# Three extra products of constant tiles per chunk in a recurrent scan on TensorE

### Which function is being tuned?

```python
def step(state, inp):
    w_c, u_c, qd_c, kd_c, qk_c, gl_c = inp
    v_new = u_c - jnp.einsum('bhck,bhkv->bhcv', w_c, state)
    o = jnp.einsum('bhck,bhkv->bhcv', qd_c, state) + jnp.einsum('bhij,bhjv->bhiv', qk_c, v_new)
    state = state * gl_c[..., None, None] + jnp.einsum('bhck,bhcv->bhkv', kd_c, v_new)
    return state, o
...
_, o = lax.scan(step, s0, xs)
```

### What was edited?

Between the products with the state and the wait for `v_new`, TensorE multiplies two constant tiles (the identity and a tile of ones, both 128x128) three times in each chunk. The results go to PSUM bank 6, which nothing reads in this stage.

```diff
                 stage_end(pe, l, S_UW)
 
+                def keep_clock(products):
+
+                    for k in range(products):
+                        mm(PS[:, 6, k % 4 * P:(k % 4 + 1) * P], ident, ones, start=True, stop=True)
+
                 for n in range(SEQ // CH):
...
                         last = mm(PS[:, n % 2, hs], w_T[:, h, t * P:(t + 1) * P], cur[:, hs], start=True, stop=True)
                     last.then_inc(ws_done, 1)
+                    keep_clock(3)
                     pe.wait_ge(vnew_ready, n + 1)
```

### What did one profiled run look like?

The page is one execution under the profiler, slowest core; times in us unless marked ns, Lnnn a source line. Parts: engine busy times, 40 slices in busy tenths (PEclk is TensorE's granted clock), DMA queues, the critical chain, the costliest instruction groups (busy, mean ns, idle before and its releaser), DMA issues.

```text
span 4652.9 us, 65532 instructions
## 1 busy us (share of the span) xinstructions
PE 4295.0 (92%) x20162; PEld 3504.9 (75%) x20162; DVE 2697.0 (58%) x5793; ACT 1528.6 (33%) x2418; POOL 1963.6 (42%) x1210
## 2 busy tenths in 40 slices
PE   6879888899999998999978798888999999999998
PEld 5738666688888887888756386666888888878887
DVE  4143622237586867888741436232475868678887
ACT  3311434333333333333333114343333333333332
POOL 3322033434343435777433210333343434367774
PEclk9967688999999999999988676889999999999999
DMA  3200011224353537999622000112243535379996
GB/s 117 90 0 1 28 73 73 84 73 145 126 198 125 201 122 268 343 339 333 253 92 90 0 1 28 73 73 91 73 145 124 201 122 202 120 285 343 337 341 244
DMA packets 218275, 695.15 MB, mean 149 GB/s; under 512 B 28032, under 2 KB 60800, under 8 KB 209936
## 3 DMA queue, kind: packets, MB, share of 16 engines
q1 hardware_dynamic: 132320, 448.83, 27.6%
q0 software_dynamic: 45888, 138.58, 7.8%
q10 hardware_dynamic: 39920, 105.92, 6.1%
HBM read 590.44 MB, written 102.79 MB: 149 GB/s over the span
## 4 chain that ended last, share of the span: by engine, by line
PE 63%; issue 23%; POOL 7%; DVE 3%; ACT 2%; DVEq 1%; ACTq 1%; POOLq 1%; DMA 0%
PE PS L447 16%; PE PS L448 16%; PE PS L449 16%; POOL u_lo L1655 6%; PE PS L499 2%; PE PS L808 1%; PE PS L489 1%; PE PS L629 1%; PE PS L628 1%; PE PS L593 1%; PE PS L579 1%; PE PS L723 1%; PE PS L623 1%; PE PS L618 1%; PE PS L656 1%
## 5 line engine op out<-in xcount | busy, mean ns | idle before, releaser
L1655 POOL TENSOR_TENSOR u_lo<-u_raw,u_hi 128x1024 fp32r<-128x1024 f32 x256 | 624.4, 2439 | 970.7 <-ACT u_hi L1079 970.7
L447 PE MATMUL PS<-h_hi,u_hi 128*128 128x512 f32 x2048 | 806.0, 394 | 2.4 <-POOL u_lo L1655 1.3
L448 PE MATMUL PS<-h_lo,u_hi 128*128 128x512 f32 x2048 | 797.3, 389 | 0.0
L449 PE MATMUL PS<-h_hi,u_lo 128*128 128x512 f32 x2048 | 797.2, 389 | 0.0
L1592 POOL TENSOR_TENSOR w_lo<-wring,w_hi 128x512 fp32r<-128x512 f32 (+1 forms) x352 | 459.2, 1309 | 619.9 <-ACT w_hi L864 616.9
L447 PE MATMUL PS<-v_hi,g_hi 128*128 128x512 f32 x1536 | 602.6, 392 | 22.8 <-DVE g_lo L1549 22.8
L448 PE MATMUL PS<-v_lo,g_hi 128*128 128x512 f32 x1536 | 601.6, 392 | 0.0
L449 PE MATMUL PS<-v_hi,g_lo 128*128 128x512 f32 x1536 | 601.2, 391 | 0.0
L1079 ACT ACTIVATE u_hi<-u_raw 128x1024 fp32r<-128x1024 f32 x256 | 271.1, 1060 | 949.1 <-PE PS L449 891.9
L1160 ACT ACTIVATE v_hi<-v_raw 128x1024 fp32r<-128x1024 f32 x256 | 271.6, 1061 | 568.6 <-PE PS L449 560.2
L1673 POOL DMA_INDIRECT v_row<-in_expert_v,row_index x256 | 382.6, 1495 | 167.6 <-DVE X L1559 110.0
(11 more groups left out here) (299 smaller groups left out, 7233.6 us busy)
## 6 DMA issues: line engine op xcount, KB each, us to landing
u_raw<-in_expert_u SPq DMA_DIRECT2D x256, 512.0 KB, 3.5
v_raw<-in_expert_v SPq DMA_DIRECT2D x256, 512.0 KB, 7.8
wring<-in_weights SPq DMA_DIRECT2D x44, 2048.0 KB, 7.8
acts_dram<-act_ring ACTq DMA_DIRECT2D x256, 256.0 KB, 2.1
saved<-acts_dram SPq DMA_DIRECT2D x64, 768.0 KB, 11.6
gates_dram<-gstage ACTq DMA_DIRECT2D x16, 2048.0 KB, 7.5
gates<-gates_dram SPq DMA_DIRECT2D x64, 512.0 KB, 6.2
crow_all<-crow_dram ACTq DMA_DIRECT2D x2, 2048.0 KB, 8.0
```

The costliest lines, as they stand in the source:

```text
L447: mm(bank_ap, a_hi, b_hi, start=first, stop=False)
L448: mm(bank_ap, a_hi, b_lo, start=False, stop=False)
L449: return mm(bank_ap, a_lo, b_hi, start=False, stop=final)
L1655: g.tensor_tensor(u_lo[:, slot, :], u_raw[:, slot, :], u_hi[:, slot, :].bitcast(f32), ALU.subtract).then_inc(ulo_ready, 1)
```

### What were the times without the change?

| | |
|---|---|
| time, median of 3 runs | 4652.38 us (4649.85 to 4658.05) |
| profiled execution, its own time | 4654.71 us |
| profiled execution, span | 4652.9 us |
| TensorE matmul (PE) busy | 4295.0 us, 92% of the span |
| VectorE (DVE) busy | 2697.0 us, 58% |
| ScalarE (ACT) busy | 1528.6 us, 33% |
| GpSimd (POOL) busy | 1963.6 us, 42% |
| chain that ended last, by engine | PE 63%, issue 23%, POOL 7%, DVE 3%, ACT 2% |

### What happened to the run time?

Run time stayed within half a per cent, down by 0.32%.

The changed kernel takes 4636.67 us (median of 7 runs) against 4652.44 us for the kernel before on the same chip, a ratio of 0.9968 with a 95% interval of 0.9956 to 0.9979: about 16 us faster, where 64 us were forecast. One of the seven runs took 7195.83 us at a mean granted clock of 0.553, where the other six have 0.930 to 0.933; the ratio leaves it out, and what held it back is open. The profiled execution took 4635.44 us, with a span of 4633.5 us.

A forecast was written before the change was run, and what follows sets the result against it. TensorE, at half clock, was taken to bound the recurrent scan. Full clock would save 2 x (7 x 4.43 + 2.1) = 66 us, giving 4586 us; the prediction was 4588 us, range 4580 to 4666 us.

The forecast's parts named there:

- The sign: Whole kernel: the change makes it faster, chance 0.64, against 0.06 for no change and 0.30 for slower.
- The three products fill the wait for the new values: Recurrent scan, TensorE: three added products, about 0.78 us at full clock, fit into the 0.84 us wait.
- The filled wait keeps the clock up, or brings it back within a chunk: Recurrent scan: with the wait filled TensorE runs at full clock, saving 4.43 us in seven chunks per layer, 2.1 in the first.
- the opposite outcome: Recurrent scan: the clock stays at half, each of 16 chunks pays 0.78 us, time 4665 us; chance of slower 0.30.
- A chunk at full clock is 5.35 us: Recurrent scan: half of the 9.01 us of work plus the 0.84 us wait, about 5.35 us instead of 9.78.
- At half clock each chunk pays 0.78 us: Recurrent scan: three added products take about 1.55 us at half clock and overrun the wait by 0.78 us.
- The stages behind the scan don't gain: Stages behind the recurrent scan: no gain expected from the change.

### Why was the prediction wrong?

The direction was right, the size was not: 4588 us were forecast, in a range from 4580 to 4666, and 4636.67 us were measured, 16 us below the kernel before instead of 64. The sign owes part of its success to luck: about half of the gain lies in stages in which the prediction expected none.

- **The three products fill the wait for the new values: right.** At full clock the wait of 0.84 us shrank to 0.17 us. The first chunk of layer 0, now at full clock throughout, took 6.00 us instead of 7.48, when its second half had run at half clock.
- **The filled wait keeps the clock up, or brings it back within a chunk: this step failed, and it is the main cause of the outcome.** With the wait filled, the clock fell in or just behind the output products of the first or second chunk, rose at most three times, and then stayed at half to the end of the scan, though TensorE was shown as busy for 42.00 of 42.00 us. Filling the wait was not enough; the output products, 64 columns wide and about half of each chunk's time, mattered as well. With these made 128 columns wide and the three products kept, the granted clock was 1.00 in every chunk of both scans, a scan fell from 77.4 to 52.3 us, and the kernel took 4601.99 us (ratio 0.9899, 0.9882 to 0.9915). With the wide products alone, the wait open, the clock fell again and the kernel took 4655.14 us (ratio 1.0018, 1.0006 to 1.0031). Six added products with narrow outputs lay between, at 4623.39 us, with the clock swinging; a chunk at full clock was 6.42 us long there, against 6.36 us with three products and wide outputs, so the wide products did not work through the length of the chunk. What it is about the narrow output products that goes with the fall stays open. The prediction held a row that warned of this, TensorE busy for 4.00 of 4.00 us in the attention at 0.50, and used it only for the opposite outcome, in which the clock stays at half. "TensorE: Matmul & The Clock Gate" of the Trainium skill, in its section "What's actually happening", says that "the default state is throttled, and activity releases the throttle". These traces agree in part: with the three products the clock came back behind its first falls in layer 0 (0.57 in one stretch, 0.97 in the next), but a TensorE shown as busy throughout then stayed at 0.50.
- **A chunk at full clock is 5.35 us: too low.** It takes 6.00 us. I halved all of the work, but the output products took 2.91 us at full clock against 4.93 us at half, not 2.47, which is 0.44 us of the 0.65 us missed. By the 6.00 us even a scan wholly at full clock would have saved 2 x (7 x 3.78 + 1.48) = 56 us, not 66.
- **At half clock each chunk pays 0.78 us: too high.** It paid 0.44 us (10.22 against 9.78). The prediction took the length of the added records, 1.55 us, for what they cost; followed at once by the next products, the products with the state and the three added ones took 1.86 and 1.42 us from start to start, where the products with the state and the wait had taken 2.84 us before. In layer 0 the first three chunks gained 1.48, 2.26 and 2.12 us, and the last five gave back 5 x 0.44 = 2.2 us, which leaves the 3.7 us by which that scan became shorter.
- **The stages behind the scan don't gain: wrong as measured, and its cause is open.** Over two profiles of each kernel the scans gave 8.3 us and the norm and attention behind them 9.2 us, together near the 16 us measured. The attention's clock comes back either early (the stretch takes 75 to 78 us) or late (79.5 to 83 us). With the kernel before, three of four layers were late and one early; with the change all four were early; in the four other kernels (wide outputs without and with the three products, six products, and the three moved behind the output products), four were late and four early. So the early return isn't the change's alone, and whether the change makes it likelier isn't shown by so few executions.

Also open is what ends the swings: why the clock came back up to three times in a scan and then no more.

### What carries over to other kernels?

Where a stage runs at half clock, don't count its idle gaps alone: read which instructions stood before each fall of the granted clock, and test whether narrow products there matter as much as the gap. The filler in the wait was free here at full clock (with wide output products a chunk took 6.36 us with it and without it) but cost 0.44 us a chunk at half, so it should come together with whatever makes the rest of the stage hold the clock. Here the filler alone was worth 16 us, the wide output products alone cost 6 us, and together they were worth 47 us. Before crediting a change with all of a small gain, compare stage by stage in two profiles, as a stage behind it can run at another clock by itself.

### What did the runs show of the hardware that was not expected?

- A TensorE shown as busy for 52.00 of 52.00 us was granted 0.50 all the time, and one with 9.79 busy of 10.00 us was granted 1.00: the busy share of the records did not tell the clock.
- Half as many columns saved little. In the timelines two output products of one head (four records) took 0.73 us at full clock with 64 columns and 0.83 us with 128; at half clock 1.23 and 1.45 us. In the Trainium skill, "TensorE: Matmul & The Clock Gate", section "Back-to-back issue gap", the spacing of pairs of weight load and product is set by both of them; this trace agrees in so far as the columns of the product alone don't set it.
- The load of the weights doesn't explain it alone. The output products with 64 columns start a record every 0.18 us at full clock (16 in 2.91 us), the products with the state, 128 columns wide, one every 0.125 us (8 in 1.00 us), and both load 128 columns of weights for each record. In the changed kernel's trace, at full clock, a weight load within a series of products with the same number of rows began 0.002 to 0.003 us after the start of the product record before it (0.107 us behind the first record of a series); where the number of rows changed from 128 to 64 or back, as it does at every output product, it began 0.20 us after that start. TensorE's busy time doesn't show these late loads. No run changes the order of the output products alone: whether the change of rows makes the load late, and whether it is these late loads or the width that goes with the fall of the clock, is not shown.
